# Two transformer blocks on one core: norms by token tile beside the other tile's products, value pieces first, attention steps with more lag and an additive mask

### Which function is being tuned?

```python
def stick_breaking(q, k, v):               # 8 heads of 128, causal
    ...
    z = jnp.einsum('bthd,bshd->bhts', qb, kb) * scale
    causal = (s_idx[None, :] < t_idx[:, None])[None, None]
    log_beta = jax.nn.log_sigmoid(z)
    log_1m_beta = jnp.where(causal, log_beta - z, 0.0)
    after = lax.cumsum(log_1m_beta, axis=3, reverse=True) - log_1m_beta
    weights = jnp.where(causal, jnp.exp(log_beta + after), 0.0)
    outs.append(jnp.einsum('bhts,bshe->bthe', weights, vb))
    ...

def first_block(x, ...):
    for l in range(DEPTH):                 # DEPTH = 2
        h = rmsnorm(x, g_mix[l])
        proj = jnp.matmul(h, w_in[l])      # 1024 x 8192
        q_r, k_r, v_r, g_r, q_s, k_s, v_s, gate_a, gate_b = jnp.split(proj, splits, axis=-1)
        ...                                # rotary, retention, group norm times silu(g_r)
        sb = stick_breaking(q_s, k_s, v_s)
        merged = jax.nn.sigmoid(gate_a) * (ret @ p_ret[l]) + jax.nn.sigmoid(gate_b) * (sb @ p_sb[l])
        x = x + merged @ w_out[l]
        h = rmsnorm(x, g_mlp[l])
        x = x + jnp.square(jax.nn.relu(h @ w_up[l])) @ w_down[l]
    return rmsnorm(x, g_final)

def second_block(x, ...):                  # one layer
    h = rms_norm(x, norm_mix_g[l])
    u_pool, q_raw, f_raw, i_raw, g_raw = jnp.split(h @ w_in[l], splits, axis=-1)
    ...                                    # pooling mixer and a gated recurrence
    x = x + jnp.concatenate([y_pool, y_hgrn], axis=-1) @ w_out[l]
    h2 = rms_norm(x, norm_mlp_g[l])
    x = x + jnp.square(jax.nn.relu(h2 @ w_up[l])) @ w_down[l]
    return rms_norm(x, final_norm_g)
```

### What does the change do?

A norm's work is ordered by token tile. At the end of an MLP the last two down pieces are multiplied tile by tile, and the sums, the norm and the turning of tile 0 are queued beside the products of tile 1; the same is done at the output product ahead of an MLP. The first two pieces after a norm are multiplied in their hi part for tile 0, then for tile 1. A layer begins with the attention value pieces, where the tokens are the stationary side, and q and k pieces alternate. The attention steps `sb_scores`, `sb_logs`, `sb_rest`, `sb_after`, `sb_out` stand at pieces 6, 7, 8, 9, 11 and every third one on (before: three steps at 12, 14, 15). The mask is added to the scaled scores on VectorE as 0 or −1e9, in place of two multiplications on GpSimd; the rounding of `rest_hi` goes from VectorE to ScalarE, the scaling of the scores from ScalarE to VectorE. The loop over the two layers is unrolled, the small loads are moved earlier, and the scalar steps of a norm on GpSimd are fused.

```diff
-        MIXER = [(name, i) for name, n in (("ga", 4), ("sbq", 4), ("sbk", 4), ("sbv", 4), ("rq", 2), ("rk", 2),
-                                           ("rv", 4), ("rg", 4), ("gb", 4), ("psb", 4), ("pret", 4), ("wout", 4))
+        MIXER = [(name, i) for name, n in (("sbv", 4), ("sbq", 4), ("sbk", 4), ("rq", 2), ("rk", 2),
+                                           ("rv", 4), ("rg", 4), ("ga", 4), ("gb", 4), ("psb", 4), ("pret", 4),
+                                           ("wout", 4))
                  for i in range(n)]
+        MIXER[4:12] = [(name, i) for i in range(4) for name in ("sbq", "sbk")]
...
+            for name, at_piece in (("sb_after", 9), ("sb_out", 11), ("sb_rest", 8), ("sb_logs", 7), ("sb_scores", 6)):
+                for p in range(SB_H // 2):
+                    if k == at_piece + 3 * p:
+                        todo.append((name, p))
+            if k in (18, 19):
+                todo.append(("rotate", k - 18))
+            for name, at_piece in (("ret_var", 27), ("ret_mean", 25), ("ret_out", 23), ("ret_scores", 21)):
...
+            def across_by_token(n, piece, use, between):
+                turned_at = n.count(0) * 4
+                pe.wait_ge(h_lo, turned_at + 2)
+                hi_products(piece, use, 0)
+                between()
+                hi_products(piece + 1, use + 1, 0)
+                pe.wait_ge(h_lo, turned_at + 4)
+                for j in range(2):
+                    hi_products(piece + j, use + j, 1)
+                    lo_products(piece + j, use + j)
...
             def mlp(n, stage, piece, use):
-                norm(n, piece, use, BY_HALF)
-                across(piece + 1, use + 1, hT)
-                down(piece + 2, Place(0, *stage), True, False, 0)
-                with pe.Fori(0, (FF_PAIRS - 2) // 2) as i:
+                turn_tile(n, 1, 0)
+                across_by_token(n, piece, use, lambda: turn_tile(n, 1, 1))
+                down(piece + 2, Place(0, *stage), True, 0)
+                with pe.Fori(0, (FF_PAIRS - 4) // 2) as i:
...
-                down(piece + 31, Place(FF_PAIRS - 1, *stage), False, True, 1)
+                across(piece + 27, use + 14, hT)
+                across(piece + 28, use + 15, hT)
+                down(piece + 29, Place(13, *stage), False, 1)
+                pe.wait_ge(u_lo, Place(15, *stage).count(1))
+                for t in range(TILES):
+                    for c in range(2):
+                        last = down_products(piece + 30, 0, t, c, False, False)
+                    if t == 1:
+                        last.then_inc(piece_used, 1)
+                    for c in range(2):
+                        last = down_products(piece + 31, 2, t, c, False, True)
+                        if (t, c) != BY_TILE[-1]:
+                            last.then_inc(down_full, 1)
...
+            def out_by_token(n, piece, moving=hT):
+                out_products(piece, 2, 0, moving).then_inc(out_full, 1)
+                out_products(piece + 1, 3, 0, moving).then_inc(out_full, 1)
+                turn_tile(n, 0, 0)
+                out_products(piece, 2, 1, moving).then_inc(piece_used, 1)
+                turn_tile(n, 0, 1)
+                out_products(piece + 1, 3, 1, moving).then_inc(piece_used, 1)
...
+            for L in range(DEPTH):                                   # VectorE, start of a layer
+                if L:
+                    down_sum(*before, 0, 0)
+                    down_sum(*before, 0, 1)
+                    convert(here + 1)
+                norm_rows(mixer_norm, Place(L), 0)
+                if L:
+                    down_sum(*before, 1, 0)
+                else:
+                    convert(here)
+                turned_lo(mixer_norm, 0, 0)
+                turned_lo(mixer_norm, 0, 1)
+                if L:
+                    down_sum(*before, 1, 1)
+                norm_rows(mixer_norm, Place(L), 1)
...
-                        dve.wait_ge(z_scaled, pair.count(1))
+                        dve.wait_ge(z_full, pair.count(1))
+                        dve.scalar_tensor_tensor(out=zs[:, :, :], in0=ps[:, 4:6, 0:CAUSAL], scalar=SB_SCALE,
+                                                 in1=mask_c[:, :].unsqueeze(1).to_broadcast([P, 2, CAUSAL]),
+                                                 op0=ALU.mult, op1=ALU.add).then_inc(z_masked, 1)
...
-                            pool.tensor_tensor(zs[:, :, :], zs[:, :, :], mask_c[:, :, :], ALU.mult).then_inc(masked_rest, 1)
...
-                            pool.tensor_tensor(wts[:, :, :], wts[:, :, :], mask_c[:, :, :], ALU.mult).then_inc(weight_ready, 1)
```

More of the change, by code:

```diff
@@ L60, in __init__ @@
     def __init__(self, fixed, *terms):
-        self.fixed, self.terms = fixed, terms
+        self.fixed = fixed + sum(reg * stride for reg, stride in terms if isinstance(reg, int))
+        self.terms = tuple(t for t in terms if not isinstance(t[0], int))
     def __add__(self, n):
@@ L386, in along, with mlp_loads @@
                 return w.rearrange("(k p) c -> p k c", p=P)[:, row:row + 4, column:column + HALF]
-            def mlp_loads(piece, up, down):
+            def mlp_loads(piece, up, down, beside=None):
                 ups = up.rearrange("(k p) (i c) -> i p k c", p=P, c=256)
@@ L398, in mlp_loads, with x_load @@
                         piece_in(here + (2 * j + 1), downs[i * 2 + (1 + j)])
-                piece_in(piece + 31, downs[FF_PAIRS - 1])
+                if beside:
+                    beside()
+                for j, source in enumerate((ups[14], ups[15], downs[13], downs[14], downs[15])):
+                    piece_in(piece + (27 + j), source)
             xt = x.rearrange("b (n p) d -> (b n) p d", p=P)
-            for t in range(TILES):
+            def x_load(t):
                 sp.dma_start(xs[:, t, :], xt[t]).then_inc(x_in[t], 16)
+            x_load(0)
+            gain_load(Place(0), g_mix[0])
             sp.dma_start(sq_c[:, 0, :], square[:, 0]).then_inc(ident_in, 16)
-            with sp.Fori(0, DEPTH) as L:
+            for L in range(DEPTH):
                 for k in range(MIX_PIECES):
@@ L418, in _ @@
                         source = across({"pret": p_ret, "psb": p_sb}[kind][L], 256 * i)
[L420 to L427, removed]
+                    piece_in(piece, source)
@@ new lines, in _ @@
+                    if k == 0 and L == 0:
+                        x_load(1)
+                    if k == 3 and L == 0:
+                        sp.dma_start(sq_c[:, 1:5, :], square[:, 1:5]).then_inc(masks_in, 16)
+                        sp.dma_start(mask_c[:, :], mask).then_inc(masks_in, 16)
+                    if k == 5:
+                        gain_load(Place(2 * L + 1), g_mlp[L])
+                    if k == 6:
+                        gain_load(Place(2 * L + 2), (g_mix[1], g_final)[L])
@@ L428, in _ @@
+                    if k == 8 and L == 0:
                         sp.dma_start(rope_c[:, :, :], rope).then_inc(consts_in, 16)
                         sp.dma_start(decay_c[:, :, :], decay).then_inc(consts_in, 16)
[L430 to L444, removed]
+                    if k == 12 and L == 1:
+                        sp.dma_start(levels_c[:, :, :], levels).then_inc(cols_in, 16)
+                        for row, part, n in ((LB_LOGIT, hgrn_lb_logits_2, HG_H), (HNORM, hgrn_norm_g_2, HG_H),
+                                             (PSCALE, pool_scale_2, 2)):
+                            sp.dma_start(hcol[:, row, 0:n], part[0].rearrange("(h p) -> p h", p=P),
+                                         allow_slow_non_contiguous=True).then_inc(cols_in, 16)
@@ L445, in _ @@
+                    if k == 16 and L == 1:
+                        sp.wait_ge(pool_w_zero, 1)
+                        for g in range(len(WINDOWS)):
+                            lo = 64 * (g % 2)
+                            sp.dma_start(pool_w[lo:lo + 64, g // 2, lo:lo + 64], pool_w_2[0, g]).then_inc(pool_w_in, 16)
+                mlp_loads(Place(MIX_PIECES, (L, LAYER_PIECES)), w_up[L], w_down[L],
+                          (lambda: gain_load(Place(5), norm_mix_g_2[0])) if L else None)
             first = DEPTH * LAYER_PIECES
@@ L498, in three, with turn_tile @@
                 return mm(o, b, hi, False, stop)
[L500 to L512, removed]
+            def turn_tile(n, t, c):
+                pe.wait_ge(h_ready, n.count(0) * 4 + (8 + 2 * t + c + 1))
+                for k in range(4):
+                    last = pe.transpose(ps[:, token_bank(t, c), k * P:(k + 1) * P],
+                                        htok[:, t, c * HALF + k * P:c * HALF + (k + 1) * P], ident)
+                last.then_inc(h_turned, 1)
@@ L514, in products, with hi_products @@
+            def hi_products(piece, use, t):
+                pe.wait_ge(hi_ready, piece.count(1) * 2)
+                if t == 0:
+                    pe.wait_ge(pair_free, use.count(1))
+                tokens = slice(t * P, (t + 1) * P)
+                for m in range(2):
```

(166 more changed lines are left out.)

299 lines of the change are left out of this document (152 added, 147 removed).

### Where does the old version spend its time?

The page is one execution under the profiler, slowest core; times in us unless marked ns, Lnnn a source line. Parts: engine busy times, 40 slices in busy tenths (PEclk is TensorE's granted clock), DMA queues, the critical chain, the costliest instruction groups (busy, mean ns, idle before and its releaser), DMA issues.

```text
span 1381.1 us, 17856 instructions
## 1 busy us (share of the span) xinstructions
PE 1275.3 (92%) x6682; PEld 1082.5 (78%) x6682; DVE 901.9 (65%) x1040; ACT 631.2 (46%) x815; POOL 128.4 (9%) x135
## 2 busy tenths in 40 slices
PE   3999999998999978999999989999968899899997
PEld 3888878886888868888778868888857787688886
DVE  3556667786666655556768866666559777666665
ACT  3645546543344335444456434333346336433342
POOL 0001122000000000011220000000022352000000
PEclk9999999999999998999999999999979899899999
DMA  5765534464556563754344545655726123455552
GB/s 184 231 186 152 153 104 140 153 190 145 184 182 185 192 202 103 237 172 148 123 126 149 183 153 160 190 193 188 216 91 189 62 63 126 128 190 193 184 182 106
DMA packets 163519, 222.21 MB, mean 161 GB/s; under 512 B 5760, under 2 KB 134016, under 8 KB 163456
## 3 DMA queue, kind: packets, MB, share of 16 engines
q1 hardware_dynamic: 163456, 221.37, 50.7%
HBM read 220.31 MB, written 1.05 MB: 160 GB/s over the span
## 4 chain that ended last, share of the span: by engine, by line
PE 69%; DVE 9%; issue 9%; DMA 4%; POOL 4%; ACT 4%; SPq 1%; DVEq 0%; POOLq 0%; ACTq 0%
PE ps L472 68%; DVE w_lo L1200 4%; DMA raw<-in_w_in_dram 3%; ACT w_hi L782 1%; DMA raw<-in_w_down_dram 1%; PE ps L508 1%; POOL retqkv L1090 1%; POOL wts L1074 1%; DVE xs L1259 0%; POOL pads L1174 0%; DVE hT L1206 0%; POOL zs L1071 0%; POOL hz L1153 0%; SPq L380 0%; DVE htmp L1591 0%
## 5 line engine op out<-in xcount | busy, mean ns | idle before, releaser
L472 PE MATMUL ps<-hT,w_hi 128*128 128x512 f32 (+1 forms) x1744 | 622.2, 403 | 4.6 <-DVE hq L1212 4.4
L1200 DVE TENSOR_TENSOR w_lo<-raw,w_hi 128x1024 fp32r<-128x1024 f32 x402 | 477.6, 1230 | 132.6 <-ACT w_hi L782 132.3
L782 ACT ACTIVATE w_hi<-raw 128x1024 fp32r<-128x1024 f32 x402 | 402.4, 1051 | 219.9 <-DMA raw<-in_w_up_dram 144.0
L472 PE MATMUL ps<-hT,w_lo 128*128 128x256 f32 (+1 forms) x1744 | 488.1, 280 | 0.0
L472 PEld LDWEIGHTS ps<-hT,w_hi 128*128 128x128 f32 x1744 | 335.7, 192 | 82.5 <-issue 5.7
L472 PEld LDWEIGHTS ps<-hT,w_lo 128*128 128x128 f32 x1744 | 337.2, 193 | 2.7 <-issue 0.7
L472 PE MATMUL ps<-w_hi,uT 128*128 128x512 f32 x768 | 251.0, 398 | 4.8 <-DVE uT L1206 4.8
L788 ACT ACTIVATE carry<-ps 128x512 f32<-128x512 f32 x122 | 72.8, 597 | 294.8 <-PE ps L472 294.5
L472 PEld LDWEIGHTS ps<-w_hi,uT 128*128 128x128 f32 x768 | 145.0, 189 | 41.0 <-DVE uT L1206 5.7
L472 PE MATMUL ps<-w_lo,uT 128*128 128x512 f32 x384 | 152.4, 397 | 0.0
L472 PE MATMUL ps<-w_hi,hT 128*128 128x512 f32 (+1 forms) x480 | 142.3, 374 | 0.0
(11 more groups left out here) (204 smaller groups left out, 1152.3 us busy)
## 6 DMA issues: line engine op xcount, KB each, us to landing
raw<-in_w_in_dram SPq DMA_DIRECT2D x77, 1024.0 KB, 5.5
raw<-in_w_up_dram SPq DMA_DIRECT2D x48, 1024.0 KB, 5.5
raw<-in_w_down_dram SPq DMA_DIRECT2D x48, 1024.0 KB, 4.8
raw<-in_w_out_dram SPq DMA_DIRECT2D x12, 1024.0 KB, 5.1
raw<-in_p_sb_dram SPq DMA_DIRECT2D x8, 1024.0 KB, 5.5
raw<-in_p_ret_dram SPq DMA_DIRECT2D x8, 1024.0 KB, 4.9
decay_c<-in_decay_dram SPq DMA_DIRECT2D x2, 768.0 KB, 8.1
xs<-in_x_dram SPq DMA_DIRECT2D x2, 512.0 KB, 3.8
```

Source lines behind the costliest of these rows:

```text
L472: return pe.matmul(o, lhsT, rhs, start=start, stop=stop)
L782: act.activation(w_hi[:, s, half], raw[:, s, half], ACT.Copy).then_inc(hi_ready, 1)
L1200: last = dve.tensor_tensor(w_lo[:, s, half], raw[:, s, half], w_hi[:, s, half].bitcast(F32), ALU.subtract)
```

### How fast was the old version?

| what | value |
|---|---|
| median of three runs | 1383.26 us |
| profiled execution, its own time | 1382.86 us |
| profiled execution, span | 1381.1 us |
| TensorE busy | 1275.3 us (92%) |
| VectorE busy | 901.9 us (65%) |
| ScalarE busy | 631.2 us (46%) |
| GpSimd busy | 128.4 us (9%) |
| moved by DMA | 222.21 MB, mean 161 GB/s |
| mean granted TensorE clock | 0.969 |

### Faster or slower?

Faster: a run takes 5.5% less time than it did.

The changed kernel takes 1307.07 us (median of four runs, 1306.05 to 1308.42) against 1384.27 us before: a ratio of 0.945, 95% interval 0.9438 to 0.9463. That is 77 us less.

What follows compares the result with a forecast made beforehand. TensorE, busy 1275.3 of 1381.1 us, was taken to set the end. The terms −16 − 8 − 10 − 6 − 4 − 8 + 5 gave −47 us, 1336; likeliest 1341, range 1318 to 1364.

Steps and rivals of the forecast that it cites:

- likeliest case: Whole kernel: 1341 us rather than the summed 1336, since some idle was expected to come back.
- −16 for idle time and clock: Starts of the three MLPs: idle of 4.8 us cut to 1.5, −10 us, and −6 for the clock.
- +15 for narrower products: First two pieces of each MLP: 32 products split by token, +5 us each, +15 in all.
- Two 256-column products cost 2 × 282 ns against 404 ns for one of 512: Products by token: the price taken for splitting one 512-column product into two narrower ones.
- Some of the idle will come back as VectorE's queue gets a new order: Whole kernel: the reason given for a likeliest 1341 us instead of the summed 1336.
- −16 idle: Two ends of a layer: TensorE idle of 10.8 us each cut to 2.5, −16 us.
- −8 clock: Two ends of a layer: 8 us back of the lower granted clock, 0.77 and 0.67.
- −8 for attention: Attention stretches: mask multiplications leave GpSimd's chain and steps get a piece or two of slack, −8 us.
- −10 for products: Layers' first norm: the split of products goes away with value pieces first, about 5 us each, −10.
- Start: −4: Start stretch, 23 us idle: norming the first tile before the second arrives may save 4 us.
- The other side: Attention stretch: VectorE stalls at a lagged step, weight splits come late, TensorE starves; near 1395, slower by over 0.5% 0.06.
- The forecast's terms for the norms, −40 in all: Layer ends and MLP starts: idle and clock terms together, −16, −8, −10 and −6 us.

### Why was the prediction wrong in size?

The forecast was −47 us by its sum, −42 by its likeliest case, with a range that ended at −65; measured were −77. The main cause of the gain is that VectorE's and ScalarE's in-order queues no longer hold a norm behind weight splits that wait for pieces still in flight, and that tile 0's norm then fits under tile 1's products: with the splits and the piece order put back together the kernel was 45.6 us slower, with the piece order alone 9.7 us (layer boundaries) and 5.0 us (MLP entries). Attention's mask and lags gave 11.8 us when put back alone, and the start is 8.2 us shorter in the trace. The 45.6 us are not an exact share: in that run each MLP took about 2.5 us more, and the first layer boundary 7 us less, than in the kernel before. With tile order, splits, attention steps and small loads all put back the kernel was still 12.9 us faster than the kernel before measured beside it; the start is 5 to 8 of these, and the rest stays unassigned.

By stage, forecast against measured:

- *MLPs: −16 for idle time and clock, +15 for narrower products; measured −31.6 in three.* This is where the forecast failed: the stage is 30.6 us off, as much as the whole sum. The failed step is "Two 256-column products cost 2 × 282 ns against 404 ns for one of 512". With 576 products split in two the kernel was 7.3 us slower in all, 13 ns a split instead of 160, so the +15 should have been about +1. The mean duration of a product is not its price, since products overlap: the starts are 0.23 us apart at 512 columns and 0.13 us at 256. The Trainium skill bears on this in "Perfetto Trace Analysis", section "Identifying the Most-Contended Engine": it calls TensorE's matmul busy share a poor measure of how close a kernel is to its limit, because matmuls are pipelined; of the mean duration as a price it says nothing. The trace agrees that they are pipelined: with the products split, 1408 of them lasted 283 ns each and kept TensorE busy for 241.4 us, not 398.
- *The same stage, its idle time.* The forecast left 1.5 us of idle and expected 3.3 back at each entry, with 2 for the clock. Idle did fall about as forecast (4.7 us to 1.6 at the first entry), but that MLP lost 8.9 us, and 7.9 of them lie between the end of the last output product and the first up product. Before, these were 8.1 us: a wait of 4.2 and three turns of a normed half tile, 1.1 us each (a later one, at the full clock, took 0.6). After, they are 0.2, with two of the turns placed between output products. The forecast's sum had the wait and some of the clock, and nothing for the turns on this path.

```profile
323.19 1.12 PE L508 MATMUL ps<-sq_c,htok 128*128 128x128 f32 x4 [4.25 <-DVE htok L1262]
...
327.05 0.80 PE L472 MATMUL ps<-hT,w_hi 128*128 128x512 f32 x1
```

- *VectorE's queue.* The forecast said "Some of the idle will come back as VectorE's queue gets a new order", and credited the tile order with all the gain at the norms. It was the other way: the tile order put back alone returned 14.7 us of the 45.6, the other 30.9 only together with the splits' old place. The wait at the entry was a load's, passed on through two queues: before, the norm's sums began 2.7 us after the last output product had ended, behind a split whose piece landed late. The Trainium skill ("Perfetto Trace Analysis", section "Tensor Engine Instruction (MATMUL, LD_WEIGHTS)") states that ScalarE, VectorE and GpSimd are strict FIFOs; the trace agrees, with VectorE idle for 2.31 us ahead of that split while the sums stood behind it.
- *Loads: not in the forecast.* In the kernel before, ten small loads stood ahead of the second block's pieces, and TensorE waited 4.0 us near the end of the second MLP for a tile held behind the split of the late piece; that MLP took 195.8 us, the others 190.5. With the loads moved to an earlier stage the three take 181.6 to 181.8. With the loads put back, beside other parts, that wait did not return (the MLP was 0.4 us longer), so their price is not shown.
- *Boundaries: −16 idle, −8 clock; measured −21.4, and 5.5 given back.* Right in size, and in part in mechanism: 12.7 and 13.0 us became 1.9 and 2.4, but the tile order alone is worth 9.7 us at both. The second block's mixer took 5.5 us longer: most of TensorE's idle time there (18.2 of 20.0 us) is waits for VectorE, and a possible cause, not tried, is that its first piece is now finished later, with two pieces multiplied together.
- *Mixers: −8 for attention, −10 for products; measured −7.6 and −13.0.* The sum came close by luck. Idle fell by 6.0 and 6.3 us, as the 11.8 us of the run with mask and lags put back confirms, where 8 were forecast. The −10 used the same wrong price as the +15: by the starts, the split that went away had cost about 1.8 us a layer (32 narrow pairs of products 0.23 us apart, against 16 whole pairs 0.35 apart). What else the mixers lost, mostly in layer 1, is in part the clock: in the first 10 us of that mixer it was 0.76 before and is 1.00 after; as an estimate, 4.8 us at the lower level cost half of that, 2.4 us. The rest stays open.
- *Start: −4; measured −8.2.* The first product began at 17.8 instead of 26.0 us. In the runs with other parts put back it began at 18.0 to 20.7, so some 3 us of this is scatter; no run put the start back.
- *The other side:* VectorE stalling at lagged steps did not happen; TensorE's idle time in the first mixer fell from 9.0 to 3.1 us with VectorE busy for 10 us more.

Striking out both product terms, the sum would have been −52 and 1331 us, still 24 above the result. So the wrong price gave the MLPs the wrong sum, but in the total its two terms nearly cancelled. The forecast's terms for the norms, −40 in all, came near the 45.6 us that returned, for another reason than the one given. What is left of the miss is made of smaller terms: some 4 us each for attention and the start, what the small loads cost, and the unassigned rest.

### What carries over to other kernels?

Where one engine does both the upkeep of a stream (splits, conversions of the next pieces) and the steps that the main engine waits for, ask of every upkeep instruction what it waits for itself: one that waits for a load does not belong ahead of a norm in an in-order queue. Price a product by the distance between starts in the timeline, not by the mean duration of a row, above all when comparing shapes. And when two stages of the same kind differ (195.8 against 190.5 us here), look for what lies only in the longer one.

### What did the runs show of the hardware?

Idle time cost twice here. In the MLP entry before, TensorE stood still for 4.7 us of 26 and the granted clock of the stretch was 0.87, and around the boundaries, with 10.8 us idle, it was 0.77 and 0.67. After, with waits of about 1.6 us at an entry and 1.0 and 1.5 us at the boundaries, the MLPs ran at 1.00. TensorE's busy time fell by 27.1 us, a third of the gain. An estimate from the mean clocks (0.969 of 1381.1 us, 0.986 of 1304.2) puts the time at the lower level at about 86 us before and 37 after, so that the clock is worth at most some 24 us. And splitting a 512-column float32 product in two, with its weights loaded twice, cost only 13 ns.
